# A hybrid decoder layer on eight cores: dense attention heads taken in pairs, with smaller edits at the start, in the scan and in the norms

## The chip, the cores and the metric

One Trainium2 chip; the program runs on 8 cores, each core with its own tokens and all the weights. The metric is device time in microseconds of the slowest core, the median of the runs. Data is fp32 throughout. The engines of a core are TensorE (matmul, in the trace PE, its weight loads PEld), VectorE (DVE), ScalarE (ACT), GpSimd (POOL) and SyncE (SP), which issues nearly all transfers (DMA).

## What is computed

One step of a decoder layer (one layer, 1024 tokens of prompt and one new token for each of 8 samples, width 1024):

```
h = LN1(alpha * x + Mix(x));   y = LN2(alpha * h + ConvFFN(h))
Mix: proj = x @ w_in
  A: dilated window attention, 3 groups x 4 heads x 64, (window, step) = (128,1), (512,4), (2048,16);
     score - m_h*|t-s|, softmax; head j of the three groups is merged by the softmax denominators
  B: gated DeltaNet, 4 heads of 128, chunked for the prompt: per chunk
     u = T (beta*v - ... S);  o = q S + attn u;  S = decay*S + k^T u
  out = (sigmoid(g1) * (A @ w_att) + sigmoid(g2) * (B @ w_dn)) @ w_o
ConvFFN(h) = W_down( GELU(conv3(h W_up_a) + b) * (h W_up_g) )
```

Merging the three groups of a head by their denominators is one softmax over all keys of the three groups; the kernel computes it so, with one row sum for each head.

## The kernel before

Every core owns the last 128 columns (tokens) of its 1024 and computes for them everything, but keys, values and the DeltaNet inputs for all it needs of the history. A sample's token and two halo tokens ride along, so late stages work on 131 columns. The weights are cut into units of 128 output columns (list UNITS), 512 KB each, which SyncE streams into a ring of 5 slots: a unit's load is issued when the unit five before it is done. TensorE walks the units in order; the other engines take the banks of PSUM empty.

Stages in order: the first two DeltaNet units k by k as x arrives (`first_units`, L567); the dense projections with the DeltaNet preparation between them; the scan (L919, 284 to 374 us); gates, merge and mix; the first norm, laid under the first up units, which work on the unnormalised input (`RAW`); up and down; the second norm and the end.

The scan goes over 9 chunks in the order of the list ORDER (L46): 0, 1, 2, the sample (CHUNKS), 3 to 7. One step n on TensorE: `state_read` (L720, keys by state; for output chunks queries by state too), `keys_turned` of the next chunk (transposes), `solve` (L738), `values_turned` of the next chunk, `state_update` (L746), `own_reads` (L753) for output chunks. On VectorE: `residual` (L1567, makes R from the state read and the scaled values), `decayed_keys` (L1557), `scaled_values` (L1562), `new_state` (L1583). On ScalarE: `values_taken` (L1144), the copy of the solution. These form a recurrence: state read, R, solve, copy, state update, new state. Four 128x128 matmuls (one for each DeltaNet head) make each TensorE part.

Between these parts are three gaps a step, 27 in all, and into them goes other work by a plan: PIECES (L121) is a list of attention pieces that PLAN (L128) spreads evenly over the gaps, and gate matmuls (`gate_products`, L850) fill each gap with three more. An attention item is a dense head (0 to 3) or the extra item (4: sample and halo tokens of all heads). For each item there are two scores and two groups (three for the extra one). `score` (L773) of a dense head multiplies 64 rows of queries by keys: first scores are one matmul of 256 columns, four of 128 columns on 32-wide column tiles (the dilated part, by residue r4), one of 128; the second are four of 224 and one of 128. Heads 0 and 2 lie on rows 0 to 63, heads 1 and 3 on rows 64 to 127. VectorE adds the penalty and takes maxima (`score` L1606, `largest` L1631), ScalarE exponentiates (`exponentials`, L1148). `group` (L803) turns up to four blocks of 128 keys through TensorE into bank 2, ScalarE copies them to the tile pt, and `value_products` (L814) multiplies with the turned weights as the stationary operand and 64 columns of values streamed, into bank 7, tokens by (head, feature). At the end VectorE scales each head's 64 columns by the inverse row sum (L1700), TensorE transposes (L945), VectorE copies into token order (L1715).

The norms: TensorE sums over channels with a matmul by a matrix of 1/1024 (`inv`), one for each of 8 tiles of 128 channels for the mean (`mean_product`, L949) and for the squares (`variance_products` L962, `last_squares_summed` L969). ScalarE takes the root, VectorE the reciprocal and one Newton step (`inverse_root`, L1375).

Of the kernel before, what the change touches and what calls it, by code (L numbers as in the profile page):

```python
# [7 lines left out]
ALU = mybir.AluOpType  # L8
# [4 lines left out]
P = 128  # L13
# [107 lines left out]
PIECES = list(SCORES[0])  # L121
for _it in range(1, EXTRA):
    PIECES += [SCORES[_it][0], GROUPS[_it - 1][0], SCORES[_it][1], GROUPS[_it - 1][1]]
    if _it == 2:
        PIECES += [("setup", 0), ("setup", 1)]
PIECES += [SCORES[EXTRA][0], GROUPS[EXTRA - 1][0], SCORES[EXTRA][1], GROUPS[EXTRA - 1][1]] + GROUPS[EXTRA]
# [6 lines left out]
UP_BANKS = 6  # L133
# [32 lines left out]
def build(nc, I, O):  # L166
    ctx = ExitStack()
    with ctx:
# [75 lines left out]
        with ExitStack() as late:  # L244
            inv = held(late, "inv", [P, P])
# [4 lines left out]
            var, root = held(late, "var", [P, LATE]), held(late, "root", [P, LATE])  # L250
            root_part = held(late, "root_part", [P, LATE])
# [12 lines left out]
        x_in = [sem(f"x_in{n}") for n in range(len(X_PIECES))]  # L264
        first_in = [[sem(f"first_in{u}_{n}") for n in range(2)] for u in range(2)]
# [37 lines left out]
        picks_cleared = sem("picks_cleared")  # L303
        stored = sem("stored")
# [24 lines left out]
        def up_bank(i):  # L329

            s = SEG0[FIRST["up"]]
            return banks[(s % 2, 1 - s % 2, 3, 5, 6, 7)[i % UP_BANKS]]

# [23 lines left out]
        SCORE = {p[1]: n for n, p in enumerate(p for p in PIECES if p[0] == "score")}  # L357
# [10 lines left out]
        def _(sp):  # L368
# [54 lines left out]
            for n, (a, z) in enumerate(X_PIECES):  # L423
                sp.dma_start(x[:, a:z, :], I["xT"][:, a:z, :]).then_inc(x_in[n], 16)
                if n == 0:
                    first_weights(1, 0)
                    first_weights(0, 1)
                elif n == 1:
# [86 lines left out]
        def _(pe):  # L515
# [51 lines left out]
            def first_units():  # L567

                for k in range(KT):
                    if k in (a for a, _ in X_PIECES):  # L570
                        pe.wait_ge(x_in[[a for a, _ in X_PIECES].index(k)], 16)
# [144 lines left out]

            def state_of(ch):
                return S8 if ch == CHUNKS else S

            def state_read(n):  # L720

                ch = ORDER[n]
                if ch == CHUNKS:
                    pe.wait_ge(s8_in, 16)
# [13 lines left out]
            def solve(n):  # L738
                ch = ORDER[n]
                pe.wait_ge(r_ready, n + 1)  # L740
                for hh in range(DN_H):
                    lhs = LT[:, ch * DN_H + hh, :] if ch < CHUNKS else ident
                    ins = nc.tensor.matmul(banks[5][:, hh * P:(hh + 1) * P], lhs, R[:, hh, :], start=True, stop=True)  # L743
                ins.then_inc(w_done, 1)

            def state_update(n):  # L746
                pe.wait_ge(w_ready, n + 1)
                for hh in range(DN_H):
                    ins = nc.tensor.matmul(banks[5][:, hh * P:(hh + 1) * P], Kd[:, n % 2, hh, :], W[:, hh, :], start=True,  # L749
# [3 lines left out]
            def own_reads(ch):  # L753
                c = OUT_CHUNKS.index(ch)
                free(6, (o_ready, OUT_ORDER.index(ch) + 1))
                for hh in range(DN_H):
                    ins = nc.tensor.matmul(banks[6][:, hh * P:(hh + 1) * P], AT[:, c, hh, :], W[:, hh, :], start=True, stop=True)
# [15 lines left out]
            def score(it, i):  # L773
                bank = banks[SCORE[it, i] % 2]
                free(SCORE[it, i] % 2, (biased, SCORE[it, i] + 1))
                q = lambda g, c: qa[half(it), 2 * g + it // 2, c]
                if it < EXTRA and i == 0:
                    k0, k1 = (keys[g][half(it), it // 2, :] for g in range(2))
                    nc.tensor.matmul(bank[:, 0:2 * P], q(0, slice(0, P)), k0[:, 3:], start=True, stop=True)
                    for r4 in range(4):  # L780
                        nc.tensor.matmul(bank[block_of(r4), 2 * P:3 * P], q(1, block_of(r4)), k1[:, r4 * P:(r4 + 1) * P], start=True,
                                         stop=True)
# [1316 lines left out]
```

## Time and profile before

| | us |
|---|---|
| median of 3 runs | 565.68 |
| lowest, highest | 563.62, 567.35 |
| the profiled execution | 563.92 |
| its span, slowest core | 562.4 |

The profile is of the slowest core of one execution. The span goes from the first to the last instruction; what the execution's own time has beyond it lies before and behind. Busy time is the union of an engine's records; mean ns of a record holds its time in the pipeline, so that records overlap and a count times a mean is more than the busy time. Granted clock is TensorE's clock as a share of 2.4 GHz.

### The profile page before, as it was taken

Reading aid. Unit: us, or ns where it says so; the run is one execution under the profiler, and the core shown is the slowest. Engines: PE = TensorE matmul, PEld = TensorE weight load, DVE = VectorE, ACT = ScalarE, POOL = GpSimd, SP = SyncE. Lnnn points to the kernel's source line nnn. Section 1 sums busy time; section 2 is a strip of 40 time slices with the busy share of each in tenths; the row PEclk is TensorE's granted clock in tenths of the full one; section 3 lists DMA queues with packets and bytes.
Section 4 is the critical chain, followed back from the end, with each engine's and each line's share of the span. In section 5 each row is a group of like instructions: output and inputs, shape, how many; then the busy total and the mean of one; then the engine's idle time right before and its main releaser. Section 6 shows DMA issues by size and latency. Waiting matters only on the chain.

```text
span 562.4 us, 11376 instructions; the slowest of 8 cores (554.6 to 562.4 us)
## 1 busy us (share of the span) xinstructions
PE 533.1 (95%) x4195; PEld 458.8 (82%) x4195; DVE 229.4 (41%) x655; ACT 120.6 (21%) x358; POOL 63.4 (11%) x79
## 2 busy tenths in 40 slices
PE   4999998999999999999999999999889999999993
PEld 2679666667779986677988888889789999999992
DVE  0035146646568730300155655653314753331014
ACT  1022222212213012202113221343112521111002
POOL 2001127646430000000100000000000000000001
PEclk9999999899999999999999999999999999999997
DMA  8831459433321147042597212137997888888961
GB/s 213 298 97 36 113 114 215 143 76 87 82 71 34 48 119 173 1 141 75 188 256 175 76 43 72 38 116 233 239 278 257 264 272 294 277 294 272 291 217 39
DMA packets 40294, 89.04 MB, mean 158 GB/s; under 512 B 15672, under 2 KB 20324, under 8 KB 39792
## 3 DMA queue, kind: packets, MB, share of 16 engines
q1 hardware_dynamic: 39488, 85.94, 51.6%
q0 software_dynamic: 752, 2.38, 1.8%
q8 instruction: 35, 0.57, 0.4%
q14 instruction: 19, 0.16, 0.1%
HBM read 83.36 MB, written 8.37 MB: 163 GB/s over the span
## 4 chain that ended last, share of the span: by engine, by line
PE 84%; DVE 6%; DMA 5%; issue 2%; ACT 1%; DVEq 0%; ACTq 0%; SPq 0%
PE bank L556 29%; PE bank L1019 9%; PE bank L549 8%; PE bank L1032 7%; PE bank L858 6%; PE bank L576 5%; DMA ring<-in_wu 4%; PE bank L996 3%; PE bank L743 2%; PE bank L641 1%; PE bank L727 1%; PE bank L988 1%; DMA x<-in_xT 1%; PE bank L749 1%; PE bank L697 1%
## 5 line engine op out<-in xcount | busy, mean ns | idle before, releaser
L556 PE MATMUL bank<-x,ring 128*128 128x343 f32 (+6 forms) x576 | 153.1, 421 | 2.1 <-DMA ring<-in_wu 2.1
L556 PEld LDWEIGHTS bank<-x,ring 128*128 128x128 f32 x576 | 101.4, 191 | 45.8 <-issue 5.3
L1019 PE MATMUL bank<-h,ring 128*128 128x131 f32 x608 | 69.0, 275 | 1.2 <-DMA ring<-in_wu 0.6
L1019 PEld LDWEIGHTS bank<-h,ring 128*128 128x128 f32 x608 | 68.6, 189 | 1.5 <-issue 1.5
L549 PE MATMUL bank<-ring,x 128*128 128x128 f32 (+1 forms) x400 | 46.5, 277 | 0.1
L549 PEld LDWEIGHTS bank<-ring,x 128*128 128x128 f32 x400 | 45.8, 191 | 0.9 <-issue 0.6
L858 PE MATMUL bank<-late_x,ring 128*128 128x131 f32 x320 | 42.7, 280 | 0.1
L1032 PE MATMUL bank<-hid,ring 128*128 128x131 f32 x352 | 41.1, 274 | 0.0
L1032 PEld LDWEIGHTS bank<-hid,ring 128*128 128x128 f32 x352 | 40.3, 189 | 0.0
L858 PEld LDWEIGHTS bank<-late_x,ring 128*128 128x128 f32 x320 | 38.1, 189 | 1.6 <-issue 0.2
L576 PE MATMUL bank<-x,ring 128*128 128x343 f32 x96 | 30.9, 486 | 7.3 <-DMA x<-in_xT 7.3
L1902 POOL TENSOR_SCALAR XF<-XF,g_cols 128x128 f32<-128x128 f32 x36 | 32.3, 909 | 20.3 <-DMA XF<-g_rows 20.3
L576 PEld LDWEIGHTS bank<-x,ring 128*128 128x128 f32 x96 | 19.6, 206 | 18.0 <-issue 9.6
L1392 DVE TENSOR_SCALAR cb<-pre,cst 128x1028 f32<-128x1028 f32 (+1 forms) x12 | 7.5, 622 | 49.2 <-ACT pre L1072 48.7
L1397 DVE SCALAR_TENSOR_TENSOR cb<-pre,cst,cb 128x1028 f32<-128x1028 f32 (+1 forms) x24 | 23.6, 983 | 1.6 <-issue 0.3
L1947 POOL TENSOR_TENSOR hc<-hc,off 128x262 f32<-128x262 f32 x4 | 2.7, 698 | 164.0 <-DVE off L1842 164.0
L1075 ACT ACTIVATE pre<-bank 128x343 f32<-128x343 f32 x16 | 7.3, 457 | 61.9 <-PE bank L556 40.4
L556 PE MATMUL bank<-late_x,ring 128*128 128x131 f32 (+1 forms) x160 | 19.1, 276 | 0.3 <-ACT pre L1068 0.3
L556 PEld LDWEIGHTS bank<-late_x,ring 128*128 128x128 f32 x160 | 18.5, 189 | 1.0 <-issue 0.9
L1833 DVE SCALAR_TENSOR_TENSOR hp<-h,bank 128x131 f32<-128x131 f32 x8 | 2.3, 292 | 38.1 <-PE bank L1032 38.1
L996 PE MATMUL bank<-merged,ring 128*128 128x131 f32 x128 | 15.6, 275 | 1.4 <-DVE merged L1735 1.4
L1466 DVE SCALAR_TENSOR_TENSOR LT<-bank,co,XF 128x128 f32<-128x128 f32 x32 | 9.0, 344 | 18.8 <-PE bank L641 18.8
(288 smaller groups left out, 647.6 us busy)
## 6 DMA issues: line engine op xcount, KB each, us to landing
ring<-in_wu SPq DMA_DIRECT2D x115, 512.0 KB, 5.1
ring<-in_wu SPq DMA_DIRECT2D x16, 384.0 KB, 4.3
XF<-g_rows POOLq DMA_DIRECT2D x9, 256.0 KB, 4.8
x<-in_xT SPq DMA_DIRECT2D x4, 514.5 KB, 7.2
x<-in_xT SPq DMA_DIRECT2D x2, 1029.0 KB, 12.8
out_shift<-in_cache SPq DMA_DIRECT2D x2, 1022.0 KB, 12.1
inverted<-inverse SPq DMA_DIRECT2D x1, 1024.0 KB, 4.6
rows<-vals SPq DMA_DIRECT2D x1, 896.0 KB, 7.3
```

Of the source, the lines that this page charges most:

```text
L549: ins = nc.tensor.matmul(bank[:, j * w:(j + 1) * w], x[:, k, b * P:(b + 1) * P], weights(u, k, w), start=k == 0, stop=k == KT - 1)
L556: ins = nc.tensor.matmul(bank[:, 0:n], weights(u, k), src, start=k == 0, stop=k == KT - 1)
L576: ins = nc.tensor.matmul(bank_of(3 * u + i)[:, 0:w], weights(u, k), x[:, k, c0:c0 + w], start=k == 0, stop=k == KT - 1)
L743: ins = nc.tensor.matmul(banks[5][:, hh * P:(hh + 1) * P], lhs, R[:, hh, :], start=True, stop=True)
L858: ins = nc.tensor.matmul(gate_bank(u)[:, 0:LATE], weights(u, k), late_x[:, k, 3:], start=k == 0, stop=k == KT - 1)
L996: ins = nc.tensor.matmul(bank[:, 0:LATE], weights(u, k), merged[:, k, :], start=k == 0, stop=k == KT - 1)
L1019: ins = nc.tensor.matmul(bank[:, 0:n], weights(u, k), src[:, k, :], start=k == 0, stop=k == KT - 1)
L1032: ins = nc.tensor.matmul(bank[:, 0:LATE], weights(u, k - a), hid[:, k, :], start=k == 0, stop=k == FT - 1)
L1392: st.link(nc.vector.tensor_scalar(dst, row[:, 3:3 + w], tap(3), None, ALU.mult))
L1397: st.link(nc.vector.scalar_tensor_tensor(dst, row[:, i:i + w], tap(i), dst, ALU.mult, ALU.add))
L1466: ins = nc.vector.scalar_tensor_tensor(dst[:, hh, :], bank[:, hh * P:(hh + 1) * P], co[:, 6, c:c + 1], E[:, ch % G_SLOTS, hh, :], ALU.mult ...
L1902: ins = nc.gpsimd.tensor_scalar(part, part, g_cols[:, c:c + 1], 0.0, ALU.subtract, ALU.min)
```

## The change

Seven edits come together.

1. Dense heads in pairs. PIECES holds `pair` entries that score two heads in one gap, with the parts of head 2p on rows 0 to 63 and of head 2p + 1 on rows 64 to 127 issued alternately, each into its own bank (0 and 1). All exponentials of a pair are issued together (`exps`). Values are the stationary operand (64 columns: one head's features) and the turned weights stream; head 2p writes rows 0 to 63 of bank 7, head 2p + 1 rows 64 to 127, so that the output is (feature, token). The inverse row sums are spread over 64 columns each, transposed in place of the output, and multiplied with it when it is brought into token order.

```diff
+PIECES = [("pair", (0, 0)), ("pair", (0, 1)), ("exps", 0), ("group", (0, 0)), ("group", (1, 0)), ("group", (0, 1)), ("group", (1, 1)),
+          ("setup", 0), ("setup", 1), ("pair", (1, 0)), ("pair", (1, 1)), ("exps", 1), ("group", (2, 0)), ("group", (3, 0)),
...
+            def score_pair(p, i):
+                heads = (2 * p, 2 * p + 1)
+                for hh in heads:
+                    free(SCORE[hh, i] % 2, (biased, SCORE[hh, i] + 1))
+                g = 1 if i == 0 else 2
+                past, c = (P, 2 * P) if i == 0 else (2 * HALF_GROUP, 0)
...
+                for r4 in range(4):
+                    for hh in heads:
+                        nc.tensor.matmul(banks[hh % 2][block_of(r4), c:c + past], qa[half(hh), 2 * g + p, block_of(r4)],
+                                         keys[g][half(hh), p, r4 * past:(r4 + 1) * past], start=True, stop=True)
...
-                if n:
+                if n > 2 * HPG:
                     value_products(n - 1)
+                elif n and n % 2 == 0:
+                    value_pair(n - 2)
...
+                    for r4 in (None,) if b in OWN_DENSE else range(4):
+                        for a in range(2):
+                            e, to = slice((it + a) * HD, (it + a + 1) * HD), half(a)
...
+                                ins = nc.tensor.matmul(banks[7][to, p * P:(p + 1) * P], v, pt[:, (n + a) % 3, j * P:(j + 1) * P],
+                                                       start=b == 0, stop=b == len(OWN_BLOCKS) - 1)
...
+                                ins = nc.tensor.matmul(banks[7][to, p * P + r4 * Q:p * P + (r4 + 1) * Q], v,
+                                                       pt[0:m, (n + a) % 3, c:c + Q], start=False, stop=False)
```

2. The first piece of x (tile 0 of the channels, 514 KB) is transferred in three column parts, and `first_units` starts with the part that has come.

```diff
+                for i, (c0, w) in enumerate(WIDE):
+                    pe.wait_ge(x0_in[i], 16)
+                    for u in range(2):
+                        if i == 0:
+                            first_weights_arrived(u, 0)
+                        nc.tensor.matmul(bank_of(3 * u + i)[:, 0:w], weights(u, 0), x[:, 0, c0:c0 + w], start=True, stop=False)
```

3. In step 0 of the scan the state is zero: no state read, and R is minus the scaled values. In the sample's step the solve against the identity and ScalarE's copy go; R is used directly.

```diff
+                if n == 0:
+                    nc.vector.tensor_scalar(R[:], Vp[ch], -1.0, None, ALU.mult).then_inc(r_ready, 1)
+                    return
...
+            def solution(ch):
+                return R if ch == CHUNKS else W
```

4. Sums of the norms on four 32-wide column tiles at once: tile k goes to rows 32*(k % 4) of the bank, VectorE copies the four partial rows (`quads`), and one matmul by a matrix of 1/32 (`joins`) adds them and spreads the result. The tiles that come last are added by a plain matmul as before.

```diff
+            def quad_sums(bank, src, ks, last):
+                for k in ks:
+                    q = k % 4
+                    ins = nc.tensor.matmul(banks[bank][block_of(q), 0:LATE], inv[:, 0:Q], src[:, k, :], start=k < 4, stop=k + 4 > last)
...
+            def quads_joined(bank, n, stop):
+                pe.wait_ge(quads_taken, n + 1)
+                return nc.tensor.matmul(banks[bank][:, 0:LATE], joins[:], quads[:, n, :], start=True, stop=stop)
```

5. `inverse_spread` in place of `inverse_root` in the norms: VectorE takes the reciprocal of the variance while ScalarE takes its root and the root's square, and three VectorE operations join them.

6. The up stage rotates over 8 banks in place of 6 (`UP_BANKS`).

7. Row sums are kept by item (part_max and part_sum at 2*item).

The scan's first steps on TensorE, before. L727 is the state read, L707 and L714 the transposes of the next chunk's keys and values, L743 the solve, L749 the state update, L858 the gates, L779 to L788 one head's scores.

```order
L727 MATMUL bank<-S,Kf 128x128 x4
L858 MATMUL bank<-late_x,ring 128x131 x2
L707 MATMUL bank<-cst,Kf 128x128 x4
L743 MATMUL bank<-R,LT 128x128 x4
L779 MATMUL bank<-keys,qa 128x256
L781 MATMUL bank<-keys,qa 32x128 x4
L783 MATMUL bank<-keys,qa 128x128
L858 MATMUL bank<-late_x,ring 128x131 x3
L714 MATMUL bank<-cst,Vf 128x128 x4
L749 MATMUL bank<-W,Kd 128x128 x4
L787 MATMUL bank<-keys,qa 32x224 x4
L788 MATMUL bank<-keys,qa 128x128
```

The same place in the change, where L725, L732, L767, L777 and L907 are the transposes, the solve, the state update and the gates, and L827 to L833 the scores of two heads.

```order
L907 MATMUL bank<-late_x,ring 128x131 x2
L725 MATMUL bank<-cst,Kf 128x128 x4
L767 MATMUL bank<-R,LT 128x128 x4
L827 MATMUL bank<-keys,qa 128x256 x2
L830 MATMUL bank<-keys,qa 32x128 x8
L833 MATMUL bank<-keys,qa 128x128 x2
L907 MATMUL bank<-late_x,ring 128x131 x3
L732 MATMUL bank<-cst,Vf 128x128 x4
L777 MATMUL bank<-W,Kd 128x128 x4
L830 MATMUL bank<-keys,qa 32x224 x8
L833 MATMUL bank<-keys,qa 128x128 x2
```

The state read is gone from the first step, and the scores of head 1 stand beside those of head 0 in the same two gaps; before, they stood in the gaps of step 1.

VectorE in the same steps, before, from the first scores of head 0 to the residual of step 1 (L1565 scaled values, L1590 new state, L1574 residual).

```order
L1618 SCALAR_TENSOR_TENSOR sb<-mask,bank 128x256
L1621 SCALAR_TENSOR_TENSOR sb<-mask,bank 128x256
L1629 TENSOR_REDUCE part_max<-sb 128x1
L1565 TENSOR_TENSOR Vf<-bank,co 128x4x128
L1590 SCALAR_TENSOR_TENSOR S<-S,cf,bank 128x128 x4
L1621 SCALAR_TENSOR_TENSOR sb<-mask,bank 128x352
L1629 TENSOR_REDUCE part_max<-sb 128x1
L1634 TENSOR_REDUCE neg_max<-part_max 128x1
L1574 SCALAR_TENSOR_TENSOR R<-bank,cf,Vf 128x128 x4
```

In the change, from the first scores of head 1, with those of head 0, the same three operations, ahead of them (L1644 scaled values, L1672 new state, L1656 residual).

```order
L1700 SCALAR_TENSOR_TENSOR sb<-mask,bank 128x256
L1703 SCALAR_TENSOR_TENSOR sb<-mask,bank 128x256
L1711 TENSOR_REDUCE part_max<-sb 128x1
L1644 TENSOR_TENSOR Vf<-bank,co 128x4x128
L1672 SCALAR_TENSOR_TENSOR S<-S,cf,bank 128x128 x4
L1703 SCALAR_TENSOR_TENSOR sb<-mask,bank 128x352
L1711 TENSOR_REDUCE part_max<-sb 128x1
L1715 TENSOR_REDUCE neg_max<-part_max 128x1
L1703 SCALAR_TENSOR_TENSOR sb<-mask,bank 128x352
L1711 TENSOR_REDUCE part_max<-sb 128x1
L1715 TENSOR_REDUCE neg_max<-part_max 128x1
L1656 SCALAR_TENSOR_TENSOR R<-bank,cf,Vf 128x128 x4
```

Two heads' operations now stand ahead of the scaled values and the new state, and two heads' ahead of the residual. The second pair has its two scores in the first two gaps of step 4, both ahead of that step's new state.

TensorE around the first norm, before (L996 mix, L955 means, L966 squares, L1019 up).

```order
L996 MATMUL bank<-merged,ring 128x131 x8
L955 MATMUL bank<-hp,inv 128x131
L1019 MATMUL bank<-hg,ring 128x133 x7
L955 MATMUL bank<-hp,inv 128x131
L1019 MATMUL bank<-hg,ring 128x133 x9
L966 MATMUL bank<-sq,inv 128x131 x8
L1019 MATMUL bank<-hg,ring 128x133 x32
```

In the change (L1055 mix, L1002 sums on column tiles, L1009 joins, L1012 single tiles, L1085 up).

```order
L1002 MATMUL bank<-hp,inv 32x131 x6
L1055 MATMUL bank<-merged,ring 128x131 x8
L1085 MATMUL bank<-hg,ring 128x133 x6
L1009 MATMUL bank<-quads,joins 128x131
L1012 MATMUL bank<-hp,inv 128x131
L1085 MATMUL bank<-hg,ring 128x133
L1012 MATMUL bank<-hp,inv 128x131
L1085 MATMUL bank<-hg,ring 128x133 x9
L1002 MATMUL bank<-sq,inv 32x131 x8
L1085 MATMUL bank<-hg,ring 128x133 x4
L1009 MATMUL bank<-quads,joins 128x131
L1085 MATMUL bank<-hg,ring 128x133 x28
```

Six means are summed together ahead of the last mix unit, where a mean stood behind each mix unit; the eight squares stand where they stood, on narrow tiles, and their join stands half a unit later.

## Rows read from the trace of the kernel before

**Rows 1.** Part 1 of the page: busy time of the engines, share of the span, instructions.

```profile
PE 533.1 (95%) x4195; PEld 458.8 (82%) x4195; DVE 229.4 (41%) x655; ACT 120.6 (21%) x358; POOL 63.4 (11%) x79
```

**Rows 2.** Stretches: length, busy time of PE, PEld, DVE, ACT, POOL, clock, DMA.

```profile
284.30:366.73 82.43, 78.45 (x736) 69.41 (x735) 50.68 (x136) 20.73 (x58) 0.00 (x0) 1.00 0.39 106
...
438.67:508.75 70.08, 68.87 (x610) 68.54 (x609) 32.62 (x148) 16.30 (x67) 0.00 (x0) 1.00 0.88 285
508.75:551.70 42.95, 42.95 (x382) 42.75 (x380) 4.28 (x15) 3.20 (x7) 0.00 (x0) 1.00 0.75 237
```

**Rows 3.** Waits of TensorE in the scan: us in all, times, longest.

```profile
PE bank L743 <- DVE R L1574: 2.2, 3, 1.0
PE bank L727 <- DVE S L1590: 0.9, 2, 0.8
```

**Rows 4.** The chain that ended last, its first rows: start, us, what.

```profile
1.51 5.51 DMA x<-in_xT
7.27 30.89 PE bank L576 x96
```

**Rows 5.** The page's DMA issues: count, KB each, us to landing.

```profile
ring<-in_wu SPq DMA_DIRECT2D x2, 64.0 KB, 3.6
```

**Rows 6.** Short stretches, TensorE alone: length, busy, clock, DMA.

```profile
284.30:286.81 2.51, 1.94 (x18) 1.00 0.90 228
...
287.87:289.27 1.40, 1.40 (x14) 1.00 1.11 230
291.46:292.39 0.93, 0.93 (x11) 1.00 1.07 399
305.99:307.01 1.02, 1.02 (x16) 1.00 0.31 117
313.64:314.28 0.64, 0.64 (x19) 1.00 0.51 192
55.79:56.49 0.70, 0.70 (x10) 1.00 0.00 0
...
429.57:431.37 1.80, 1.80 (x19) 1.00 0.76 275
```

**Rows 7.** TensorE's groups by form: rows*columns of weights, output, count, busy us, mean ns.

```profile
L825 PE MATMUL bank<-vals,pt 128*128 128x64 f32 x32 | 5.7, 280 | 0.0
...
L697 PE MATMUL bank<-LT,Y 64*64 64x64 f32 x64 | 4.2, 220 | 0.0
...
L665 PE MATMUL bank<-XF,LT 32*32 32x32 f32 x128 | 2.2, 191 | 0.0
...
L830 PE MATMUL bank<-by,pt 112*32 112x64 f32 x64 | 1.7, 225 | 0.0
```

**Rows 8.** VectorE in step 0 of the scan: start, us, operation.

```profile
289.52 0.42 DVE L1618 SCALAR_TENSOR_TENSOR sb<-mask,bank 128x256 f32<-128x256 f32 x1 [2.26 <-PE bank L783]
...
290.98 0.68 DVE L1565 TENSOR_TENSOR Vf<-bank,co 128x512 f32<-128x512 f32 x1
...
291.72 1.12 DVE L1590 SCALAR_TENSOR_TENSOR S<-S,cf,bank 128x128 f32<-128x128 f32 x4
...
292.76 0.51 DVE L1621 SCALAR_TENSOR_TENSOR sb<-mask,bank 128x352 f32<-128x352 f32 x1
...
294.40 1.12 DVE L1574 SCALAR_TENSOR_TENSOR R<-bank,cf,Vf 128x128 f32<-128x128 f32 x4 [0.24 <-PE bank L727]
```

**Rows 9.** Two stretches in the projections, columns as in rows 2.

```profile
94.00:98.00 4.00, 1.88 (x12) 1.44 (x11) 2.07 (x5) 1.44 (x5) 2.99 (x5) 1.00 0.66 128
98.00:102.00 4.00, 4.00 (x9) 2.39 (x8) 2.81 (x6) 0.70 (x5) 4.00 (x5) 0.57 0.88 211
```

**Rows 10.** The end, VectorE from the variance to the root: start, us, operation.

```profile
553.68 0.29 DVE L1847 SCALAR_TENSOR_TENSOR var<-bank,off_sq 128x131 f32<-128x131 f32 x1 [0.17 <-PE bank L972]
...
554.48 0.98 DVE L1377 RECIPROCAL root<-root 128x131 f32<-128x131 f32 x1 [0.51 <-ACT root L1332]
...
556.66 0.30 DVE L1380 SCALAR_TENSOR_TENSOR root<-root_part,root 128x131 f32<-128x131 f32 x1
```

More of the change, by code:

```diff
@@ L331, in up_bank, with solved @@
             s = SEG0[FIRST["up"]]
-            return banks[(s % 2, 1 - s % 2, 3, 5, 6, 7)[i % UP_BANKS]]
+            return banks[(s % 2, 1 - s % 2, 3, 5, 6, 7, 2, 4)[i % UP_BANKS]]
+        def solved(n):
+            return sum(ch < CHUNKS for ch in ORDER[:n + 1])
         def last_seg(u):
@@ L845, in filling @@
                         score(*arg)
-                    else:
+                    elif kind == "pair":
+                        score_pair(*arg)
+                    elif kind == "group":
                         group(*arg)
@@ L947, in _ @@
             gate_products("turned")
-            def mean_product(ln, n, k):
-                pe.wait_ge(hp_ready, ln * KT + k + 1)
-                if ln == 0 and k == 0:
-                    pe.wait_ge(inv_ready, 1)
-                rest = ln == 1 and k >= CENTRE_TILES
-                last = KT - 1 if ln == 0 or rest else CENTRE_TILES - 1
-                ins = nc.tensor.matmul(banks[3 if rest else 2][:, 0:n], inv[:], hp[:, k, 0:n], start=k == (CENTRE_TILES if rest else 0),
-                                       stop=k == last)
-                if ln == 1 and k == CENTRE_TILES - 1:
-                    ins.then_inc(centre_summed, 1)
-                if k == KT - 1:
-                    ins.then_inc(mean_done, 1)
@@ L1182, in filling @@
                         group(*arg)
-                    elif arg[0] > 0 and arg[1] == 0 and arg[0] < EXTRA:
-                        exponentials(arg[0] - 1, 0)
+                    elif kind == "exps" and arg < HPG // 2:
+                        exponentials(2 * arg, 0)
+                        exponentials(2 * arg + 1, 0)
+                    elif kind == "exps":
+                        for i in range(len(GROUPS[EXTRA])):
+                            exponentials(EXTRA, i)
                 gates_taken(at)
@@ L1638, in filling @@
                 for kind, arg in PLAN[at]:
-                    if kind == "score":
-                        score(*arg)
-                        if arg[1] == len(SCORES[arg[0]]) - 1:
-                            largest(arg[0])
+                    if kind in ("pair", "score"):
+                        for it in (2 * arg[0], 2 * arg[0] + 1) if kind == "pair" else (EXTRA,):
+                            score(it, arg[1])
+                            if arg[1]:
+                                largest(it)
             pairs_taken(0)
```

274 lines of the change are left out of this document (160 added, 114 removed).

## Prediction

> **What bounds the kernel now.** Read part 1 of the page first [rows 1]: TensorE is busy 533.1 of 562.4 us on the slowest core, every other engine less than half. A change pays if it takes work off TensorE, or takes away one of its few waits, and it pays back whatever wait it adds there. Second, the stretches by stage [rows 2]: in the scan (284.30 to 366.73) TensorE works 78.45 of 82.43 us and VectorE 50.68, so a VectorE step that is lengthened in one place can show on TensorE; in the up stage (438.67 to 508.75) TensorE has 1.2 us idle in 70, with the transfer engines at 0.88. Third, what TensorE waits for in all [rows 3]: in the scan for the residual R and the state S, both made on VectorE, 3.1 us together. Fourth, the chain's first rows [rows 4]: until 7.27 us nothing runs on TensorE, because the first piece of x lands 5.51 us after its issue.
>
> An fp32 matmul stands in the trace as two records; 610 of them in the up stage take 68.87 us [rows 2], so 0.113 us a record of 131 columns, and 0.226 a matmul. I use that below for any dense matmul of about 128 columns (a transpose is one record).
>
> **The change part by part.** All terms are in us of the slowest core, minus is faster.
>
> Start. x's first piece comes in thirds (172 KB for 514). The row of a 64 KB transfer has 3.6 us to landing [rows 5], the whole piece took 5.51 [rows 4]; in proportion to size a third takes about 4.1, so TensorE starts near 1.51 + 4.1 + 0.25 = 5.8 in place of 7.27: -1.5. Bounds: 0 (the thirds land together) and -1.9 (3.6 us). Behind it stands only dense work of the same kind, so what is gained is kept. SyncE issues two DMAs more ahead of the second piece; TensorE needs that piece about 5 us after its start, so I cost this at nothing.
>
> First step of the scan. The state is zero, its read is dropped, and R is minus the scaled values, made by one VectorE operation before TensorE asks for it. From the read's first record to the solve's went 2.51 us [rows 6]; two gate matmuls and four transposes, 8 records or 0.9 us, stay: -1.6. In the sample's step the solve against the identity goes (8 records): -0.9. ScalarE's copy of its result goes too and is hidden anyway.
>
> Scores. One head costs 1.40 us for its first scores and 0.93 for the second [rows 6], four heads 9.3. Two heads now lie on row halves 0 to 63 and 64 to 127, and write different banks. If the halves run side by side a pair takes what one head took, say 0.1 more: 2 x 2.43 = 4.9, so -4.4. If they take turns, each pair adds the second head's streaming (records of 256, 128, 128, 224 and 128 columns, two each, at 0.113 per 131: 1.5 us): 7.8, so -1.5. The nearest row for side by side is L665 [rows 7]: 128 records of 32 columns on two tiles that differ in rows and columns take 2.2 us, 0.017 each, where 32 columns alone need 0.028. I take -4.4.
>
> Values. One head costs 1.02 + 0.64 [rows 6], four 6.6. Now values are the weights (64 columns wide) and 128 or 32 columns of the turned weights stream, two heads on column halves. Per pair: 8 dense records per head, side by side, 0.9; the residue blocks are 3 x 4 x 2 heads x 2 = 48 records. A record of that kind is not in the trace. Nearest below is L830, 32-wide loads on four tiles, 1.7 / 64 = 0.027; nearest above is L697, 64-wide loads on one tile, 4.2 / 64 = 0.066 [rows 7]. Two tiles share the latter, so I take 0.035: 1.7, with 0.3 for switching 2.9 a pair, 5.8 in all: -0.8. Ends: -1.6 and +2.2.
>
> A rule speaks against this part. L830's matmuls read the same rows and differ only in their columns, yet a record takes 0.027 where its 64 streamed columns alone need 0.055: the loads lie under the other tiles' streams [rows 7]. The Trainium skill ("TensorE: Matmul & The Clock Gate", Part 3, The mechanism) says that a weight load overlaps running matmuls only when its row group differs, and the two heads' values share all rows. By that rule each residue record would pay half of a 128-wide load and its own stream, some 0.08, and the values would come to 10 us, +3.5 in place of -0.8. The trace disagrees, by L830.
>
> New waits in the scan. Both heads' scores now stand together in VectorE's queue, ahead of what TensorE needs next. VectorE spends 1.46 us on a head's first scores, 0.74 on the scaled values, 1.04 on the state, 1.4 on the second scores, 1.1 on R [rows 8]. First pair, counted from T, the end of its first scores on TensorE. VectorE has the state at T + 0.2 + 2.9 + 0.7 + 1.1 = T + 4.9. TensorE meanwhile has gates 0.7, transposes 0.45, state update 0.9, the second scores 1.0 (not before the second head's banks are read, T + 2.2) and gates 0.7: T + 3.9, so it waits 1.0 to 1.1. Then R comes at 4.9 + 2.8 + 1.1 = T + 8.8, while TensorE is through state read, gates and transposes at T + 7.0: waits 1.8. The second pair has both halves inside one step: state at T + 0.2 + 2.9 + 0.7 + 2.8 + 0.7 + 1.1 = T + 8.4, TensorE through at T + 6.0: waits 2.4. With 0.2 at each pair's second scores the sum is 5.6. Behind these waits on TensorE stand gate matmuls and the next chunk's work, for which nobody else is in a hurry. Of today's 3.1 us [rows 3] 0.6 went with the first step; of the rest I let 1.6 go, as the four heads' scores stand in two of the nine steps now, where they stood in five. Net +4.0, ends +1 and +5.6.
>
> A long wait can cost more than itself. Before 98 us TensorE was idle for 2.1 of 4 us, and in the 4 us behind it the granted clock is 0.57 in the mean, that is mostly 1.2 GHz, with 9 records where the neighbours have more [rows 9]: 0.43 x 4 = 1.7 us lost. The waits of 1.8 and 2.4 lie about there; the longest one before in the scan was 1.0 and the clock stayed at 1.00 [rows 2, 3]. I charge 1.0, ends 0 and 3.4.
>
> Scan: -1.6 - 0.9 - 4.4 - 0.8 + 4.0 + 1.0 = -2.7.
>
> Norms. Before each norm 16 matmuls with the averaging weights stood on TensorE; the 8 squares took 1.80 [rows 6], the means the same. Now six means and eight (second norm: seven) squares run on four 32-wide column tiles at once, plus joins and tile sums. L607 shows such tiles: 8 records of 288 columns in 0.70 [rows 6], 0.088 each against 0.25 alone. With 131 columns and two rounds I take 0.6 for a set: first norm 0.6 + 0.6 + 4 x 0.226 = 2.1 for 3.6, -1.5; second, ahead of the last unit's end, 1.6 for 3.2 (14 matmuls): -1.5. Bounds for each 0 (tiles take turns) and -1.7. VectorE's copies of the sums stand in a chain that is covered: in the first norm by six units of up work (11 us). What is late next here is weight transfers: 0.88 of the engines in the up stage, 0.75 in the down stage [rows 2]. They still have room, and so I keep both terms.
>
> Up stage: two more banks remove a wait on the evicted product, 1.2 us idle in all: -0.3 (0 to -0.9), as transfers then bind. End: from the variance's start to the root's end went 556.96 - 553.68 = 3.3 [rows 10]; now the reciprocal of the variance (0.98 in the old chain, the same rows) runs beside ScalarE's root and square, and three operations follow: -0.7 (0 to -1).
>
> Sum: -1.5 - 2.7 - 1.5 - 0.3 - 1.5 - 0.7 = -8.2. The profiled execution took 563.92 (its span is 562.4), so 555.7; against the median of 565.68, from which I forecast, 557.5.
>
> **Rivals.** (1) VectorE's lumps mostly hide: the steps without scores catch up, waits come to +1 and the clock holds. -8.2 - 3.0 - 1.0 = -12.2, 553.5. For it: VectorE is idle 32 of 82 us in the scan. Against: the lump stands on the recurrence itself. (2) The clock falls at three waits, the two above and R of the last step, which waits for VectorE's variance: -8.2 - 1.0 + 5.1 = -4.1, 561.6. (3) The pairing doesn't do what it says: halves take turns and values cost 0.066 a record: -8.2 + 2.9 + 3.0 = -2.3, 563.4. L665 speaks against it, though on quarters and not halves. By the skill's rule above the values alone would give -8.2 + 4.3 = -3.9, 561.8; it goes with this case. (4) Slower: each residue record costs what L825 shows for a 128-wide load with its switch, 5.7 / 32 = 0.178 [rows 7]. Then a pair takes 8.5 + 1.2, both 19.4, +12.8 for the values: -8.2 + 0.8 + 12.8 = +5.4, 571.1. With 96 such records it decides from 0.035 + 8.2 / 96 = 0.12 a record on. For it: values are a new form here; against: L697 loads 64 columns at 0.066.
>
> **How the numbers follow.** Forecast 0.55, with its own spread from -5 to -11; (1) 0.15; (2) 0.15; (3) 0.10; (4) 0.05. About 1%, 5.7 us, is what a measurement of this kernel can tell from no change. Faster by more: 0.55 x 0.92, all of (1), a quarter of (2), little of (3): 0.71. Slower by more: (4) at its worse end, 0.04. The rest 0.25. The range goes from 552.0, a little past (1), to 563.0, which takes in (2) and leaves out most of (3) and (4).
>
> **What would show it.** Right: TensorE's first record near 5.8; a pair's scores 2.4 to 2.6 us in two groups; a pair's values near 2.9; TensorE waiting 1.5 us or more for R in the second step and 2 or more for S behind the second pair; the norms' sets 0.6 each; the root 0.7 sooner after the variance. Wrong: a pair's scores over 3.5 (turns), granted clock under 1 anywhere in the scan beyond one place, or transfer waits in the down stage, which would mean that the norm's gain was lent and not given.

## The result and the profile after

The changed kernel takes 560.36 us in the median (16 runs), the kernel before 563.62 beside it (16 runs): ratio 0.9946, 95% interval 0.9923 to 0.9969. That is 3.0 us off, where 8.2 were forecast. Some executions of either kernel are some per cent slower as a whole; the medians hold them, while the ratios, the intervals and what is said of the cores leave them out. The profiled execution took 562.96.

Part 1 of the page of after, its slowest core: TensorE's busy time is 3.2 us less than in [rows 1], on a core that, as shown next, did part of its work at the lower clock.

```profile
PE 529.9 (94%) x4187; PEld 455.9 (81%) x4187; DVE 229.9 (41%) x654; ACT 121.2 (22%) x359; POOL 61.9 (11%) x80
```

The view of the cores is what to read next. Span and mean granted clock of each core, after:

```profile
core 0: 561.4 us, clock 0.978
core 1: 550.1 us, clock 0.996
core 2: 557.3 us, clock 0.984
core 3: 552.3 us, clock 0.990
core 4: 554.0 us, clock 0.991
core 5: 559.9 us, clock 0.986
core 6: 552.1 us, clock 0.995
core 7: 556.0 us, clock 0.992
```

The order of the clocks is nearly that of the spans. Cores 1 and 6 run 9 to 11 us ahead of core 0 with the same program. In the kernel before, the eight clocks of the profiled execution are 0.991 to 0.995 and the spans 554.6 to 562.4. Where core 0 lost its clock, by stretches (columns as in [rows 2]: length, busy time of the five engines, clock, transfers):

```profile
283.78:375.00 91.22, 81.41 (x815) 73.16 (x814) 53.38 (x146) 24.12 (x63) 0.00 (x0) 0.94 0.36 101
328.70:332.10 3.40, 3.40 (x34) 3.07 (x34) 1.30 (x5) 0.92 (x2) 0.00 (x0) 0.50 0.00 0
366.30:373.10 6.80, 6.80 (x59) 6.08 (x58) 1.77 (x8) 2.78 (x5) 0.00 (x0) 0.50 0.01 4
410.60:414.00 3.40, 3.22 (x15) 3.25 (x16) 0.00 (x0) 0.00 (x0) 0.00 (x0) 0.51 0.78 275
```

0.50 is the lower of the two levels, 1.2 GHz. In the scan core 0 runs 10.2 us at it and so loses 5.1 us; in the scan of before the clock was 1.00 [rows 2]. The first of these stretches begins right behind the wait for S in the sixth step, the second behind the wait for R in the last, the third behind a wait of 2.5 us for weights. One more, of 3.4 us near 97 us, is not of the change alone: core 3 of before had it too [rows 9]. Over the eight cores the clock fell in the scan on cores 0, 2, 3 and 5; on core 5 one of its two falls there stands behind a wait of 1.94 us for weights in the second step. The two waits of the scan are on every core, so I show them on core 1, which kept its clock. TensorE's waits in the scan (us in all, times, longest), to be held against [rows 3]:

```profile
PE bank L750 <- DVE S L1672: 4.5, 6, 1.9
PE bank L767 <- DVE R L1656: 3.3, 2, 1.7
PE bank L785 <- DVE Vf L1644: 0.6, 1, 0.6
PE bank L830 <- DVE sb L1703: 0.6, 2, 0.3
PE bank L725 <- DVE Vf L1662: 0.4, 1, 0.4
PE bank L732 <- DVE Kd L1639: 0.3, 1, 0.3
```

9.7 us, where before had the 3.1 of [rows 3] and one line more, 3.9 in all:

```profile
PE bank L757 <- DVE Vf L1565: 0.8, 2, 0.6
```

The pair itself is short. TensorE on core 1: a pair's first scores, its second scores, and the second of the two groups of a pair's values (start, us, operation):

```profile
314.68 0.70 PE L827 MATMUL bank<-keys,qa 64*128 64x256 f32 x4
315.31 0.45 PE L830 MATMUL bank<-keys,qa 64*32 64x128 f32 x16
315.70 0.49 PE L833 MATMUL bank<-keys,qa 64*128 64x128 f32 x4
316.12 0.94 PE L907 MATMUL bank<-late_x,ring 128*128 128x131 f32 x6
...
318.71 0.61 PE L830 MATMUL bank<-keys,qa 64*32 64x224 f32 x16 [0.32 <-DVE sb L1703]
319.25 0.49 PE L833 MATMUL bank<-keys,qa 64*128 64x128 f32 x4
319.68 0.94 PE L907 MATMUL bank<-late_x,ring 128*128 128x131 f32 x6
...
321.78 0.84 PE L907 MATMUL bank<-late_x,ring 128*128 128x131 f32 x6
324.56 1.13 PE L750 MATMUL bank<-S,Kf 128*128 128x128 f32 x8 [1.95 <-DVE S L1672]
...
326.06 1.12 PE L870 MATMUL bank<-pt,by 112*64 112x32 f32 x32
327.01 0.42 PE L865 MATMUL bank<-pt,vals 128*64 128x128 f32 x4
327.36 0.94 PE L907 MATMUL bank<-late_x,ring 128*128 128x131 f32 x6
```

From start to the next group's start: 316.12 - 314.68 = 1.44 for two heads' first scores (1.40 for one in [rows 6]), 319.68 - 318.71 = 0.97 for the second (0.93 for one). The residue records of the values take (327.01 - 326.06) / 32 = 0.030 us.

The start on core 6, which shows what became of the earlier first record:

```profile
4.24 5.46 PE L584 MATMUL bank<-x,ring 128*128 128x343 f32 x12 [4.24 <-DMA x<-in_xT]
10.99 10.81 PE L594 MATMUL bank<-x,ring 128*128 128x343 f32 x36 [1.28 <-DMA x<-in_xT]
22.37 14.11 PE L594 MATMUL bank<-x,ring 128*128 128x343 f32 x48 [0.57 <-DMA x<-in_xT]
```

TensorE starts at 4.24, where this core started at 6.46 before (the 7.27 of [rows 4] is core 3), and then waits 1.28 and 0.57 us for x's later pieces. On its 12 first records it spends 5.46 us, where 36 of the same kind take 10.81.

The second norm and the end, on core 0 (TensorE, then VectorE):

```profile
548.90 0.65 PE L1002 MATMUL bank<-sq,inv 128*32 128x131 f32 x14
...
551.65 0.46 PE L1012 MATMUL bank<-hp,inv 128*128 128x131 f32 x2 [0.55 <-DVE hp L1931]
...
553.08 0.29 DVE L1947 SCALAR_TENSOR_TENSOR var<-bank,off_sq 128x131 f32<-128x131 f32 x1 [0.17 <-PE bank L1012]
553.48 0.98 DVE L1821 RECIPROCAL root<-var 128x131 f32<-128x131 f32 x1
...
555.73 0.30 DVE L1825 SCALAR_TENSOR_TENSOR root<-root_part,root 128x131 f32<-128x131 f32 x1
```

A set of 14 records takes 0.65 us. The root is ready 556.03 - 553.08 = 2.95 us after the variance's start, 3.28 in [rows 10].

### The profile page after: what moved, and what is told of

Read it like the earlier page. It is cut to its first block, busy times and chain, and to the rows that moved or that the text cites. A ratio compares the mean times of both kernels' runs of the same rounds, so it can differ in the third digit from the quotient of the medians.

```text
span 561.4 us, 11360 instructions; the slowest of 8 cores (550.1 to 561.4 us)
## 1 busy us (share of the span) xinstructions
PE 529.9 (94%) x4187; PEld 455.9 (81%) x4187; DVE 229.9 (41%) x654; ACT 121.2 (22%) x359; POOL 61.9 (11%) x80
## 4 chain that ended last, share of the span: by engine, by line
PE 86%; DVE 6%; DMA 5%; issue 2%; ACT 0%; DVEq 0%; ACTq 0%; SPq 0%
PE bank L566 29%; PE bank L1085 14%; PE bank L559 8%; PE bank L1100 6%; PE bank L907 5%; PE bank L594 4%; DMA ring<-in_wu 4%; PE bank L1055 3%; PE bank L659 1%; PE bank L750 1%; PE bank L767 1%; PE bank L584 1%; DVE S L1672 1%; PE bank L1047 1%; PE bank L777 1%
## 5 line engine op out<-in xcount | busy, mean ns | idle before, releaser
L566 PEld LDWEIGHTS bank<-x,ring 128*128 128x128 f32 x576 | 101.4, 191 | 46.0 <-issue 5.4
L1085 PE MATMUL bank<-h,ring 128*128 128x131 f32 x608 | 68.6, 274 | 0.0
L1085 PEld LDWEIGHTS bank<-h,ring 128*128 128x128 f32 x608 | 68.5, 189 | 0.0
L907 PE MATMUL bank<-late_x,ring 128*128 128x131 f32 x320 | 43.0, 282 | 0.1
L907 PEld LDWEIGHTS bank<-late_x,ring 128*128 128x128 f32 x320 | 38.7, 192 | 1.9 <-issue 1.1
L2001 POOL TENSOR_SCALAR XF<-XF,g_cols 128x128 f32<-128x128 f32 x36 | 30.5, 861 | 22.9 <-DMA XF<-g_rows 22.9
L594 PE MATMUL bank<-x,ring 128*128 128x343 f32 x84 | 24.5, 452 | 0.1
L594 PEld LDWEIGHTS bank<-x,ring 128*128 128x128 f32 x84 | 15.8, 189 | 8.8 <-issue 0.7
L1055 PE MATMUL bank<-merged,ring 128*128 128x131 f32 x128 | 16.5, 293 | 2.5 <-DMA ring<-in_wu 2.5
L1055 PEld LDWEIGHTS bank<-merged,ring 128*128 128x128 f32 x128 | 16.1, 206 | 2.8 <-issue 2.8
```

The source lines that it names most:

```text
L566: ins = nc.tensor.matmul(bank[:, 0:n], weights(u, k), src, start=k == 0, stop=k == KT - 1)
L594: ins = nc.tensor.matmul(bank_of(3 * u + i)[:, 0:w], weights(u, k), x[:, k, c0:c0 + w], start=k == 0, stop=k == KT - 1)
L907: ins = nc.tensor.matmul(gate_bank(u)[:, 0:LATE], weights(u, k), late_x[:, k, 3:], start=k == 0, stop=k == KT - 1)
L1055: ins = nc.tensor.matmul(bank[:, 0:LATE], weights(u, k), merged[:, k, :], start=k == 0, stop=k == KT - 1)
L1085: ins = nc.tensor.matmul(bank[:, 0:n], weights(u, k), src[:, k, :], start=k == 0, stop=k == KT - 1)
L2001: ins = nc.gpsimd.tensor_scalar(part, part, g_cols[:, c:c + 1], 0.0, ALU.subtract, ALU.min)
```

## The experiments

Theory F (falls): the work became less by about 5 us on a core that keeps its clock, and the longer waits let the clock fall, which the slowest of eight cores collects. Theory W (waits and sizes): the falls are as common before, and the rest lies in work and waits. In the table "slowest" is the mean of the slowest core's span, "at full clock" the mean span of the cores whose mean clock is 0.993 or more, and "low" the share of cores at 0.988 or less, over all cores of the executions compared (4 to 15 executions of 8 cores).

| kernel | median us | ratio to before (95%) | slowest | at full clock | low |
|---|---|---|---|---|---|
| e1 before | 561.75 | 1.0008 (0.9994 to 1.0023) | 560.3 | 556.8 | 0% |
| changed | 560.36 | 0.9946 (0.9923 to 0.9969) | 559.0 | 552.4 | 35% |
| e12 changed, again | 559.75 | 0.9962 (0.9943 to 0.9981) | 557.6 | 552.2 | 45% |
| e2 waits filled | 556.52 | 0.9915 (0.9896 to 0.9934) | 555.1 | 552.5 | 0% |
| e13 waits filled, again | 557.61 | 0.9926 (0.9903 to 0.9950) | 555.6 | 552.1 | 0% |
| e3 all but the pairing | 555.82 | 0.9906 (0.9880 to 0.9931) | 554.7 | 551.4 | 0% |
| e5 the pairing alone | 568.20 | 1.0100 (1.0075 to 1.0126) | 565.9 | 558.8 | 50% |
| e8 own variance later | 556.84 | 0.9913 (0.9895 to 0.9931) | 555.4 | 550.2 | 9% |
| e4 spread order | 550.55 | 0.9803 (0.9779 to 0.9828) | 548.9 | 546.1 | 0% |
| e6 spread, old start | 550.95 | 0.9809 (0.9790 to 0.9827) | 549.5 | 546.6 | 0% |
| e7 spread, old norms and end | 554.05 | 0.9857 (0.9835 to 0.9879) | 552.5 | 549.3 | 2% |
| e9 spread, second order | 551.81 | 0.9813 (0.9778 to 0.9848) | 549.7 | 545.1 | 2% |
| e10 spread, wait near 94 filled | 550.56 | 0.9807 (0.9780 to 0.9833) | 549.1 | 546.5 | 0% |
| e11 both | 550.33 | 0.9795 (0.9769 to 0.9821) | 548.7 | 545.6 | 3% |

**e1, the kernel before, core by core.**

> The kernel before, unchanged, timed again so that its cores can be seen one by one. Theory F (clock falls): the changed kernel's work is about 5.5 us less on a core that keeps its clock, and most of that is given back because its long waits in the scan let the granted clock fall for 3.4 us at a time (1.7 us lost each) and the slowest of eight cores carries about three such falls. F expects the kernel before to have few: slowest core's mean clock 0.990 or higher, most cores 0.993 to 0.996, one fall or none each. Theory W (waits and sizes): the falls are as common before, the slowest core's mean clock is 0.984 to 0.988 here too, and the missing 5 us lie in the work and the waits themselves.

Its slowest core's clock is 0.991 in the mean, no core stands at 0.988 or less, 74% at 0.993 or more. In the profiled executions of the kernel before and of e1 no core of 16 falls under 1.00 in the scan; in those of the changed kernel and of e12 it is 9 of 16. The falls in the scan belong to the change; a fall near 97 us is on 3 of the 16 before and on 5 of the 16 after.

**e2, the waits filled.** The edit:

```diff
+            def spent(n, at):
+                if n:
+                    pe.wait_ge(biased, SCORE[at] + 1)
+                for _ in range(n):
+                    nc.tensor.matmul(banks[0][:, 3 * P:4 * P], ident, ident, start=True, stop=True)
             for n, ch in enumerate(ORDER):
+                spent(7 if n == 5 else 0, (2, 1))
                 state_read(n)
...
+                spent(6 if n in (1, ALL - 1) else 0, (0, 1) if n == 1 else (EXTRA, 0))
                 solve(n)
```

> The changed kernel, with matmuls that nobody reads put ahead of the three longest waits of the scan (7 ahead of the state's read of the sixth step, 6 each ahead of the solves of the second and the last), 0.226 us each, so 1.4 to 1.6 us of a wait of 1.7 to 1.95. F: the moments at which the waits end stay where they are within 0.2 us, the clock from 284 to 376 us stays at 1.00 on nearly all cores, the slowest core gains 2 to 4 us against the changed kernel: 556.5 to 558.5, ratio to before 0.987 to 0.991. W: no gain, 560 to 561.

TensorE of e2's core 2 at the sixth step's read of the state:

```profile
321.15 0.84 PE L907 MATMUL bank<-late_x,ring 128*128 128x131 f32 x6
321.82 1.72 PE L964 MATMUL bank<-cst 128*128 128x128 f32 x14
323.93 1.13 PE L750 MATMUL bank<-S,Kf 128*128 128x128 f32 x8 [0.39 <-DVE S L1681]
```

The read starts 323.93 - 321.15 = 2.78 us behind the start of the gates, in the changed kernel 324.56 - 321.78 = 2.78: S comes no sooner. What went is idleness alone, and with it every low core (in the profiled executions of e2 and e13 no core of 16 falls in the scan), and the slowest core comes nearer to the others. Cores at full clock are where they were (552.5 and 552.4). F holds. W is refuted in that the falls are as common before; the waits that it names are there.

**e3, all but the pairing.** The edit takes back PIECES, `score_pair`, `value_pair`, the exponentials' order and the outputs' scaling, and keeps the rest.

> The changed kernel with the pairing alone undone: scores, values, their plan and the heads' outputs as before, all other edits kept. F: TensorE's waits in the scan for VectorE are back near 3 us, no core's clock falls there, and though a core at full clock has no less work than in the changed kernel (the pairs save 5.9 us of scores and values and pay 5.8 us of waits), the slowest core is 2 to 3 us faster: 557 to 558.5. W with pairing that pays as predicted: 0 to 1 us slower than the changed kernel, 560.5 to 561.5.

0.9906, with no low core, and 1.2 us under the range that F gave. TensorE's waits in the scan, core 6:

```profile
PE bank L769 <- DVE R L1643: 1.6, 2, 1.0
PE bank L752 <- DVE S L1659: 0.9, 2, 0.8
PE bank L787 <- DVE Vf L1631: 0.8, 2, 0.6
```

3.3 us, against 9.7 with the pairs. At full clock the changed kernel is 552.4 - 551.4 = 1.0 us longer: 6.4 us of waits against, by that difference, 5.4 of work saved. The traces agree: from the first solve to the mix go 119.7 us here and 120.6 in the changed kernel, means of eight cores without what half clock cost them. On the chip of e1 to e4, where e12 ran too, the pairing costs 0.9962 - 0.9906 = 0.0056, or 3.1 us.

**e4, the spread order.** The pairs stay on TensorE. PLAN is written out, with the second halves of each pair in the step behind the first, and VectorE has a plan of its own that takes one head in a gap:

```diff
-                for kind, arg in PLAN[at]:
-                    if kind in ("pair", "score"):
-                        for it in (2 * arg[0], 2 * arg[0] + 1) if kind == "pair" else (EXTRA,):
-                            score(it, arg[1])
+                if at in TAKEN:
+                    score(*TAKEN[at])
...
+TAKEN = {(0, 1): (0, 0), (0, 2): (1, 0), (1, 1): (0, 1), (1, 2): (1, 1), (4, 1): (2, 0), (4, 2): (3, 0), (5, 1): (2, 1), (5, 2): (3, 1),
+         (7, 0): (EXTRA, 0), (7, 1): (EXTRA, 1)}
...
                 residual(n)
+                if n == ALL - 1:
+                    own_variance(0)
```

> The changed kernel with the same pairs on TensorE, but VectorE takes one head's scores at a time, in gaps of their own over two steps for each pair (first halves in one step, second in the next), and the first own variance stands behind the last residual. F: TensorE's waits for R and S in the scan go from 7.8 us to 3 or less, none over 1.0, the clock stays at 1.00 in the scan, and the slowest core comes to 551.5 to 554.5. Rival (VectorE's whole load in the scan binds, not its order): the waits come back at other places, 4 us or more in all, and the time stays at 557 or above.

0.9803, two per cent under the kernel before and, on this chip (e12), 1.6 under the changed one; no later order that was tried beats it by more than the intervals. Waits in the scan, core 6:

```profile
PE bank L755 <- DVE S L1677: 3.5, 4, 1.1
PE bank L790 <- DVE Vf L1649: 0.6, 1, 0.6
PE bank L772 <- DVE R L1661: 0.3, 1, 0.3
```

4.4 us for 9.7. For R and S they are 3.8, not the 3 expected, and the longest is 1.1, not 1.0; the time is 1 us under the expected range. VectorE's load in the scan is the same (55.1 us busy on core 6, 55.3 on core 1 of the changed kernel), so the order bound the scan and not the amount. Of the 6.3 us at full clock (552.4 - 546.1) about 2.2 belong to the moved variance, as e8 shows.

**e5, the pairing alone**, on the kernel before.

> The kernel before with the pairing alone: two heads' scores in row halves, values as weights, their plan and the heads' outputs; nothing else of the change. F: on a core that keeps its clock the pairs save about 5.3 us of TensorE work and pay 6.4 us of waits, net +1; with the falls of the slowest core (3 to 4 us) the time is 2 to 5 us above the kernel before, ratio 1.003 to 1.009, and a third of the cores stand at a mean clock of 0.988 or less. Prediction's own terms (scores -4.4, values -0.8, waits +4.0 or more, clock +1.0): no change, ratio 0.998 to 1.002.

1.0100, more than expected. The same chip's kernel before has its slowest core at 560.3 and its full-clock cores at 557.1: the pairing adds 1.7 us at full clock and 5.6 us on the slowest core, so 3.9 us are falls. Its cores:

```profile
core 2: 566.7 us, clock 0.981
...
core 5: 557.2 us, clock 0.994
```

**e6 and e7, the start and the norms undone** in the spread order: e6 loads x's first piece whole again; e7 takes back the quads, the two banks and the new root.

> The spread order (e4) with the start undone: x's first piece comes whole again. Prediction: what the start gains is kept, so this is 1.5 us slower than the spread order, ratio to before about 0.983. Theory L (lent): in the traces TensorE starts 1.9 us sooner with the thirds, but is at most 1.0 sooner at the end of the first units and not sooner at 265 us, as it then waits for x's later pieces and for the weights near 94 us; so this is within 0.6 us of the spread order, 0.979 to 0.982.

> The spread order with the norms and the end undone: means and squares by whole averaging weights again, six up banks, the old inverse root. Prediction's terms (-1.5, -0.3, -1.5, -0.7): 4.0 us slower than the spread order, ratio about 0.987. Read from the traces of the changed kernel (mix to down 1.8 sooner, down to the last matmul 0.75 instead of 1.5, end 0.2 instead of 0.7): 2.5 to 3 us slower, ratio 0.9845 to 0.986.

e6 is 0.0006 (0.3 us) above the spread order, well inside the intervals, which by themselves would also allow 1.5. The cores at full clock are 0.5 us longer, and 0.4 of it lies between the two chips' kernels before (556.7 and 557.1). The traces have TensorE's first record at 6.7 us in e6 and 5.0 in the spread order, and the first solve of the scan at 282.3 and 282.7 (means of eight cores): the start's gain is lent. e7 is 0.0054, 3.0 us, above the spread order, and 3.2 at full clock, with the same 0.4 between the chips.

**e8, one wait taken away.** The changed kernel with `own_variance(0)` moved behind the last `residual`, as in e4, and nothing else.

> The changed kernel with one thing moved: VectorE makes the first own variance behind the last step's residual, not ahead of it. F: the wait of 1.7 us for R in the last step goes below 0.6, one of the places where the clock falls (366 us) goes with it, and the slowest core gains 1.5 to 3 us: 557.5 to 559, ratio to before 0.989 to 0.992. Rival (the wait is taken by the next thing VectorE owes, the own outputs' scaling): the same as the changed kernel within 0.5 us.

The last step's wait for R is gone (of the two 1.7s one is left), full-clock cores gain 552.4 - 550.2 = 2.2 us, low cores fall from 35% to 9%. In the profiled execution three cores still show half clock in the scan, all behind the sixth step's S; none at the last step.

**e9 to e11, further orders.** e9 moves pieces behind the state updates (the first pair's second halves from gap (1, 0) to (1, 2), the set-ups to (4, 2) and (5, 2)); e10 puts six unread matmuls ahead of the wait for weights near 94 us; e11 has both.

> The spread order with pieces moved to where TensorE still waits 0.8 to 1.1 us for S: the second halves of the first pair and the two set-ups into gaps right behind a state update, the first head's scores on VectorE behind the state instead of ahead of it. Expected: idle in the scan from 4.6 to about 2.5 us, 2 us off, 548 to 549, ratio to before 0.975 to 0.978. Rival: the waits move to R, no gain, 0.980.

> The spread order with six matmuls that nobody reads (1.4 us) ahead of the wait for weights near 94 us, where 4 of its 8 cores stood at half clock for 3.4 us afterwards. F: no core shows that fall, cores whose wait was over 1.4 us gain 1.7 us, those without a fall change by less than 0.5, and as the slowest core is one that had it, the time falls by 1 to 1.7 us: ratio 0.977 to 0.979. Rival: the fall there comes with the load on the transfers and not with TensorE's idleness: the falls stay, 0.980 to 0.982.

> Both of the last two together: if the two effects add, 0.9715 to 0.976 of the kernel before; if they don't, no better than the better of the two.

None beats e4 by more than the intervals, so the gains expected of e9 and of e10 are missed, and the two do not add up in e11. e9 gains 1.0 us at full clock, and its waits for S fall from 3.5 to 1.8 us, but TensorE then comes too early for its weights on six of eight cores (0.9 to 2.6 us at the longest). Its waits on core 4:

```profile
PE bank L756 <- DVE S L1677: 1.8, 4, 0.8
PE bank L913 <- DMA ring<-in_wu: 1.8, 1, 1.8
```

In the profiled execution of e10 no core fell near 94 us, where 4 of 8 had in e4, and 96% of all its cores stand at 0.993 or more (75% in e4). That the unread matmuls did it is likely but not shown: in e2 and e13, without them, no core of 16 fell there either. The time did not move; why that loss was worth nothing was not followed up.

**e12 and e13, the clock's share on one chip.**

> The changed kernel, unchanged, beside the next one on one chip, so that the clock's share of what was lost stands apart from the chip's: the two were timed on different chips so far. F: a third or more of its cores at a mean clock of 0.988 or less; cores at 0.993 or more stand 4 to 5 us below the same cores of the kernel before, but the slowest core only 1 to 3 us.

> The changed kernel with the unread matmuls ahead of its three longest waits, as before, on the chip of the run beside it. F: cores at 0.993 or more at the same span as the changed kernel's within 0.7 us, nearly no core under 0.989, and the slowest core 2 to 4 us faster than the changed kernel's: that difference is what the falls cost. W: under 1 us between the two.

Full-clock cores agree (552.2, 552.1); the slowest core differs by 557.6 - 555.6 = 2.0 us, the ratios by 0.0036, also 2.0 us. The falls of the changed kernel cost about 2 us on this chip, at the lower edge of what F expected. The table's 559.0 - 555.1 = 3.9 between the changed kernel and e2 was read on two chips and does not measure it.

## Why the prediction was wrong

The step that failed is the price of the new waits in the scan, +4.0, in the sentence that let 1.6 us of the old waits go because the scores stand in two of nine steps. The runs show +6.4 in its place (9.7 against 3.3 in e3). The lumps themselves were priced 0.8 too high: for S in the first pair's step 0.5 (1.0 to 1.1 forecast), for R in the second step 1.67 (1.8), for S behind the second pair 1.95 (2.4), at the second scores 2 x 0.32 (0.4), 4.8 for 5.6. The error is in the rest. Of the 2.5 us for R and S that e3 has, 0.9 was to be left; outside the lumps 3.7 stand there, and the small waits for Vf and Kd are 0.5 more.

Behind three steps that have no dense head's scores now (1, 2 and 5, counted from 0) TensorE has only gate matmuls and at most a few transposes between a state update and the next read, and waits there 0.77, 0.45 and 0.34 us, where e3 has no wait; the last step's R went from 0.99 to 1.67. One such place, behind the state update of step 1, in the changed kernel (core 1):

```profile
294.69 0.84 PE L907 MATMUL bank<-late_x,ring 128*128 128x131 f32 x6
296.29 1.13 PE L750 MATMUL bank<-S,Kf 128*128 128x128 f32 x8 [0.77 <-DVE S L1672]
```

In e3 (core 6) a head's second scores, L818 and L819, stand there too, and the read L752 waits for nothing:

```profile
293.06 0.58 PE L818 MATMUL bank<-keys,qa 64*32 64x224 f32 x8
293.57 0.49 PE L819 MATMUL bank<-keys,qa 64*128 64x128 f32 x2
293.98 0.94 PE L889 MATMUL bank<-late_x,ring 128*128 128x131 f32 x6
294.76 1.05 PE L752 MATMUL bank<-S,Kf 128*128 128x128 f32 x8
```

What the pairs took off TensorE had been cover for VectorE's state. So rival (1), in which the steps without scores catch up, was the wrong way round.

Term by term, in us of a core at full clock where nothing else is said:

- Start, -1.5: the first record came even sooner (4.1 to 5.8 over the cores, 6.0 to 8.5 before), but "what is gained is kept" failed: 0.1 to 0.5 are left (e6). TensorE waits again for x's later pieces, and for weights or for ScalarE's tile near 94 to 99 us. The transfer engines were 0.67 to 0.71 busy in the first 37 us. The Trainium skill ("Perfetto Trace Analysis", DMA Optimizations) says that splitting a transfer may let some chunks start sooner, and that the whole may complete sooner if the transfer engines are generally idle. Here they were not, and the trace shows the sooner start without the sooner end.
- First state read -1.6, sample's solve -0.9: right. From the start of the inverses' last product to the first solve go 16.3 us in place of 17.9, and in e3 the sample's step is 9.5 us in place of 10.4.
- Scores -4.4: right. 1.44 + 0.97 = 2.41 a pair for 2.43. They run side by side.
- Values -0.8: better. 1.27 + 1.30 = 2.6 a pair for 2.9, a residue record 0.030 for 0.035. With the scores, that refutes rival (3), halves in turn and 0.066 a record, and rival (4), 0.12 or more. By the Trainium skill's rule on row groups ("TensorE: Matmul & The Clock Gate", Part 3, The mechanism) it would have been 0.08; here too both tiles share all rows, and the trace disagrees with it.
- Clock +1.0: 2.0 on the slowest core (e12, e13), 3.9 where the pairing stands alone (e5). The mechanism was right, the size too small: I charged the falls as if on one core, and the metric takes the slowest of eight, which has the most of them. In the scan of the changed kernel's two profiled executions all but one stand behind S of the sixth step or R of the last one, both of which rival (2) names; it charged 5.1 for them, which is what the profiled slowest core lost in the scan, while the mean cost is 2.0.
- Norms, up and root, -4.0: -2.8 to -3.2 (e7). The sets took 0.57 to 0.73 for the 0.6 forecast. The second norm brought less than its 1.5: from the first down product to the last variance go 44.92 us on seven of the eight cores before, and 43.76 to 44.94 after, with new waits of 0.2 to 0.9 us for weights on four cores. The root is 0.33 sooner instead of 0.7, because the reciprocal (553.48 to 554.46) ends behind ScalarE's two operations (554.19) and stays on the path.

Added up from the runs: -0.4 - 2.5 + 1.0 - 3.1 = -5.0 at full clock (-4.4 to -4.6 measured, changed against before), and +2.0 for the falls: -3.0, the size of the result. Forecast without the clock: -9.2. Of the 4.2 between the two sums, the waits are 2.4, the start 1.1 and the norms and root 0.9, less 0.2 for work.

By its number rival (3), -2.3, comes nearest to the result, and it is refuted: the number alone would have named the wrong cause. Two signs of being wrong came, the lower clock at more than one place in the scan and the waits for weights in the down stage.

## What to carry to other kernels

In a recurrence that goes back and forth between two engines, work on the waiting engine is cover: before taking 5 us off it, list for each step what will still stand between each request and its answer, and move the other engine's lumps apart first (with the same pairs the kernel came to 0.9962 or to 0.9803 of before on one chip, by the order alone). With a metric of the slowest of several cores, price anything that strikes cores by chance at the worst core, and look at the view of the cores before any other. A start that comes sooner is worth little (0.1 to 0.5 of 1.5 us here) until the next thing that is waited for comes sooner too.

## What was not expected of the hardware

- With the same instructions and the same waits, the granted clock falls on some cores and not on others: behind the waits of 1.7 and 1.95 us, TensorE busy on both sides of them, 35 to 45% of the cores come to a mean clock of 0.988 or less, and 0% when 1.4 to 1.6 us of these waits are filled with matmuls. Behind the waits of up to 1.0 us in the scan of the kernel before the clock stayed at 1.00 on all 16 profiled cores.
- A 64-wide weight load with 32 streamed columns costs 0.030 us a record when two heads alternate on column halves with all rows shared.
